# A four-layer fp32 block on one core: modulation summed on ScalarE and GpSimd, low-rank products in rounded parts, a new order at the recurrence's start

### What is the reference?

```python
ada = (c @ w_ada[l] + b_ada[l])[:, None, :]
sh1, sc1, gt1, sh2, sc2, gt2 = jnp.split(ada, 6, axis=-1)
h = rms_norm(x, norm1_w[l]) * (1.0 + sc1) + sh1
proj = h @ w_in[l]
...
w_log = -jax.nn.softplus(-(w0 + jnp.tanh(w_low) @ w2).astype(f32)) - 0.5
a = jax.nn.sigmoid((a0 + a_low @ a2).astype(f32))
g = jax.nn.sigmoid(g_low) @ g2
...
x = x + gt1 * ((g_att * y_att + g_rwkv * y_rwkv) @ w_o[l])
h = rms_norm(x, norm2_w[l]) * (1.0 + sc2) + sh2
x = x + gt2 * conv_ffn(h, w_up[l], conv_w[l], conv_b[l], w_down[l])
return rms_norm(x, norm_f_w)
```

### What does the change do?

There are three parts. First, a half-block of the modulation is multiplied by `c` on ScalarE (four pieces of 256 columns, in place) and added up on GpSimd; for each block TensorE only sums `ada_part` over partitions, by two matmuls with a column of ones, and VectorE adds the bias. The rows' DMA and the transpose in the merge are gone. Second, for tiles 1 to 7 of the recurrence `w2`, `a2` and `g2` and their inputs are split into rounded and remaining parts by ScalarE and GpSimd, loaded twice or more where parts are stacked over partitions, and multiplied as fp32r. Third, attention's last division comes behind the recurrence's first VectorE steps, the key of tile 1 is made earlier, tile 0 takes bank 0 where later tiles take bank 5 (`five(i)`, `keep_banks`, `arriving`), and TensorE makes tile 1's value product before it starts to solve tile 0.

```diff
-            ring.append((("w2a2", i), [(0, 0, None, w2[:, c]), (LOW, 0, None, a2[:, c])], None))
+            ring.append((("w2a2", i), [(p0, at, None, w[:, c]) for at, w in ((0, w2), (P, a2)) for p0 in (0, LOW)], None))
             for j in (IN_K, IN_R, IN_V) if i else ():
                 rwkv_in(i, j)
-            ring.append((("g2", i), [(0, 0, None, g2[0:P, c]), (P - 32, P, None, g2[P:GATE_LOW, c])], None))
+            ring.append((("g2", i), [(0, 0, None, g2[0:P, c])] + [(p0, P, None, g2[P:GATE_LOW, c]) for p0 in range(0, P, 32)], None))
...
-    def ada_half_pe(self, n, b):
-
-        key = ("ada", n)
-        self.T.wait_ge(*self.loaded(key))
+    def ada_half_act(self, n):
+
+        raw = self.raw_of(("ada", n))
+        self.A.wait_ge(*self.loaded(("ada", n)))
+        for g in range(4):
+            rows = raw[:, g * ADA:(g + 1) * ADA]
+            self.A.activation(rows, rows, ACT.Copy, bias=0.0, scale=self.col("c", n % 2 * 4 + g)
+                              ).then_inc(*self.S.ada_scaled(*((n,) if g == 3 else ())))
+
+    def ada_half_pool(self, n):
+
+        G, S_, block = self.G, self.S, n // 2
+        part, raw = self.ada_part[:, block % 2, :], self.raw_of(("ada", n))
+        two, four = raw[:, 0:2 * ADA], raw[:, 2 * ADA:4 * ADA]
+        G.wait_ge(*S_.ada_scaled.at(n))
+        G.tensor_tensor(two, two, four, ALU.add).then_inc(*S_.ada_used(n, "two"))
+        G.wait_ge(*S_.ada_used.at(n, "two"))
+        if n % 2 == 0:
+            if block >= 2:
+                G.wait_ge(*S_.ada_row.at("turn", block - 2))
+            G.tensor_tensor(part, two[:, 0:ADA], two[:, ADA:], ALU.add).then_inc(*S_.ada_used("ada", n))
+        else:
+            G.tensor_tensor(part, part, two[:, 0:ADA], ALU.add).then_inc(*S_.ada_used(n, "one"))
+            G.wait_ge(*S_.ada_used.at(n, "one"))
+            G.tensor_tensor(part, part, two[:, ADA:], ALU.add).then_inc(*S_.ada_used("ada", n))
+
+    def ada_turn_pe(self, block, b):
+
+        self.T.wait_ge(*self.S.ada_used.at("ada", 2 * block + 1))
         self.empty(b)
...
-        raw = self.raw_of(key)
-        for g in range(4):
-            ins = self.mm(self.bank[b][32 * g:32 * g + 32, 0:ADA], self.c_wide[:, n % 2 * 4 + g, :],
-                          raw[:, g * ADA:(g + 1) * ADA], True, True)
-        ins.then_inc(*self.S.plain_used(*key))
-        self.emptied[b] = (self.S.dve_ada, ("half", n))
-
...
-    def ada_half_dve(self, n, b):
-        V, S_ = self.V, self.S
-        part = self.ada_part[:, n // 2 % 2, :]
-        V.wait_ge(*S_.plain_used.at("ada", n))
...
-            V.wait_ge(*self.own("dve"))
-            ins = V.tensor_tensor(part, part, self.bank[b][:, 0:ADA], ALU.add)
-        else:
-            ins = V.tensor_copy(part, self.bank[b][:, 0:ADA])
-        ins.then_inc(*S_.dve_ada("half", n))
...
-    def ada_keep(self, block):
...
         for u in range(2):
-            self.Y.dma_start(self.ada_rows[2 * block + u:P:32, :], self.ada_part[0:P:32, block % 2, u * P:(u + 1) * P]
-                             ).then_inc(*self.S.ada_kept(*((block,) if u else ())))
...
-    def ada_turn_pe(self, b):
...
+            ins = self.mm(self.bank[b][:, u:u + 1], self.ada_part[:, block % 2, u * P:(u + 1) * P], self.ones[:, 0:1],
+                          u == 0, u == 1)
+        ins.then_inc(*self.S.ada_row("turn", block))
+        self.emptied[b] = (self.S.dve_ada, ("column", "of", block))
+
+    def ada_turn_dve(self, block, b):
+        n = 2 * DT + 2 * block
+        self.V.wait_ge(*self.S.ada_row.at("turn", block))
+        self.V.tensor_tensor(self.mod[:, n:n + 2], self.bank[b][:, 0:2], self.cols("b_ada", 2, n),
+                             ALU.add).then_inc(*self.S.dve_ada("column", "of", block))
...
-        return [(n, 8 * (pair - 1) + n if pair and n < 8 else None, 6 + (n + pair) % 2) for n in range(9)]
+        turns = {3: 0, 5: 1, 7: 2, 8: 3}
+        return [(n, 4 * (pair - 1) + turns[n] if pair and n in turns else None, 6 + (n + pair) % 2) for n in range(9)]
 
...
-                if half is not None:
-                    self.ada_half_pe(half, 13 - b)
+                if turn is not None:
+                    self.ada_turn_pe(turn, 13 - b)
                     yield
...
     def att_project_act(self, pair):
-        for n, half, b in self.att_beside(pair):
+        for n, turn, b in self.att_beside(pair):
             if n < 8 and (pair or n):
                 self.round_unit(("qkv", pair, n + 1))
-            for _ in range(3 if half is None else 4):
+            for _ in range(3 if turn is None else 4):
                 yield
             if n % 3 == 2:
                 self.A.wait_ge(*self.S.product.at("qkv", pair, n))
                 self.att_coming(self.A.copy, pair, n, b).then_inc(*self.S.act_att("coming", pair, n))
+            if pair and n < 8:
...
         for n in range(9):
             if pair or n >= 2:
                 self.lower_unit(("qkv", pair, n))
+            if pair and n < 8:
+                self.ada_half_pool(8 * (pair - 1) + n)
...
-        first, halves = 8 * (PAIRS_ATT - 1), ((0,), (1, 2), (3,), (4,), (5,), (6, 7))
-        return [(key, tuple(first + n for n in halves[m]), 6 + (m + PAIRS_ATT) % 2) for m, key in enumerate(units)]
+        return [(key, 6 + (m + PAIRS_ATT) % 2) for m, key in enumerate(units)]
+
+    HALVES_BESIDE = ((0, 1), (2, 3), (4, 5), (6, 7), (), ())
+    TURNS_BESIDE = ((), (0,), (1,), (2,), (), (3,))
+
+    def halves_beside(self, m):
+        return [8 * (PAIRS_ATT - 1) + n for n in self.HALVES_BESIDE[m]]
+
+    def turns_beside(self, m):
+        return [4 * (PAIRS_ATT - 1) + n for n in self.TURNS_BESIDE[m]]
...
-                if m < len(halves):
-                    self.ada_half_pe(halves[m], 13 - b)
+                if m == 1:
+                    for block in self.turns_beside(place):
+                        self.ada_turn_pe(block, 13 - b)
                     yield
...
-        units = [key for key, _, _ in self.beside()]
-        for m, (key, halves, b) in enumerate(self.beside()):
+        units = [key for key, _ in self.beside()]
+        for m, (key, b) in enumerate(self.beside()):
             self.round_unit(units[m + 1] if m + 1 < len(units) else ("rwkv", 1, IN_K))
-            for _ in range(4 + len(halves)):
+            for _ in range(5):
                 yield
+            for half in self.halves_beside(m):
+                self.ada_half_act(half)
...
             run(weave((self.att_mix_dve(i), 1), (self.att_project_dve(i + 1), 3)))
         run(weave((self.att_mix_dve(PAIRS_ATT - 1), 1), (self.beside_dve(), 2)))
-        self.att_divided_dve(PAIRS_ATT - 1)
         self.end("dve", "attention")
 
...
-        for key, _, _ in self.beside():
+        for m, (key, _) in enumerate(self.beside()):
             self.lower_unit(key)
+            for half in self.halves_beside(m):
+                self.ada_half_pool(half)
...
-        for q in range(4):
+        if i:
+            T.wait_ge(*S_.rank_lowered.at("w2a2", i))
+            high, lower = R.rank_high[:, 0, :], R.rank_lower[:, 0, :]
+            self.mm(self.bank[one][:], high[:, 0:P], R.decay_low[:], True, False)
+            self.mm(self.bank[two][:], high[:, P:2 * P], R.rate_low[:], True, False)
+            decay = self.mm(self.bank[one][:], lower[0:LOW, 0:P], R.decay_low[0:LOW, :], False, True)
+            rate = self.mm(self.bank[two][:], lower[LOW:P, P:2 * P], R.rate_low[LOW:P, :], False, True)
+        for q in range(0 if i else 4):
...
-            rate = self.mm(self.bank[two][:, cols], raw[LOW:2 * LOW, 0:P], R.low[LOW:2 * LOW, cols], q == 0, q == 3)
+            rate = self.mm(self.bank[two][:, cols], raw[LOW:2 * LOW, P:2 * P], R.low[LOW:2 * LOW, cols], q == 0, q == 3)
...
-        return (5, 3) if i else (2, 3)
+        return ((2, 3), (0, 3))[i] if i < 2 else (5, 3)
 
     @staticmethod
     def square_bank(i):
+        return 5 if i > 1 else 0
...
+    @staticmethod
+    def five(i):
         return 5 if i else 0
...
+    def rank_round_act(self, what, i):
+
+        A, S_, R = self.A, self.S, self.rw
+        key, n = (what, i), ("w2a2", "g2").index(what)
+        A.wait_ge(*self.loaded(key))
+        if i > 1:
+            A.wait_ge(*S_.plain_used.at(what, i - 1))
+        A.copy(R.rank_high[:, n, :], self.raw_of(key)[:, 0:2 * P]).then_inc(*S_.rank_rounded(*key))
+
+    def rank_lower_pool(self, what, i):
+
+        G, S_, R = self.G, self.S, self.rw
+        key, n = (what, i), ("w2a2", "g2").index(what)
+        third = slice(2 * 32, 3 * 32)
+        G.wait_ge(*S_.rank_rounded.at(*key))
+        if n == 0:
+            G.tensor_tensor(R.rank_lower[:, n, :], self.raw_of(key)[:, 0:2 * P], R.rank_high[:, n, :].bitcast(F32),
+                            ALU.subtract).then_inc(*S_.rank_lowered(*key))
+        else:
+            G.tensor_tensor(R.rank_lower[:, n, 0:P], self.raw_of(key)[:, 0:P], R.rank_high[:, n, 0:P].bitcast(F32),
+                            ALU.subtract).then_inc(*S_.rank_lowered())
```

(153 more changed lines are left out.)

20 lines of the change are left out of this document (removed).

### What did one profiled run look like?

How to read it: one execution, slowest core, us unless ns; L and a number is a source line. 1 busy time by engine, 2 the same in 40 slices (tenths; PEclk the granted TensorE clock), 3 DMA queues, 4 the chain that set the end, 5 groups by cost and what they waited for, 6 DMA issues and landing times.

```text
span 2370.8 us, 33767 instructions
## 1 busy us (share of the span) xinstructions
PE 2288.2 (97%) x14267; PEld 1820.4 (77%) x14267; DVE 1469.9 (62%) x1824; ACT 698.2 (29%) x868; POOL 881.4 (37%) x418
## 2 busy tenths in 40 slices
PE   6999998899999999899999999999999999999998
PEld 4777775677767787688888788888888888888887
DVE  5234445687775514676665588788844468888633
ACT  3122223344334322322222322322222333222212
POOL 4322221111111444444444344444444434444442
PEclk8999999999999999999999999999999999999999
DMA  6434341122132243233333233333332322333331
GB/s 237 141 111 130 116 125 51 42 57 48 39 70 53 63 138 93 66 95 98 98 112 98 67 101 99 98 96 97 103 102 85 105 80 84 103 98 97 109 95 56
DMA packets 412296, 222.64 MB, mean 94 GB/s; under 512 B 33951, under 2 KB 409714, under 8 KB 410866
## 3 DMA queue, kind: packets, MB, share of 16 engines
q1 hardware_dynamic: 385762, 207.40, 30.2%
q10 hardware_dynamic: 26384, 13.08, 2.0%
HBM read 214.61 MB, written 5.77 MB: 93 GB/s over the span
## 4 chain that ended last, share of the span: by engine, by line
PE 88%; DVE 6%; ACT 2%; DMA 2%; POOL 1%; issue 1%; SPq 1%; DVEq 0%; ACTq 0%; POOLq 0%
PE bank L312 87%; PE bank L315 1%; SPq L1548 1%; DMA rw_sixteen<-inverses 0%; DMA inverses<-rw_solved 0%; DMA w_raw<-in_w_att_out 0%; DVE h_low L2132 0%; DVE g_c L2417 0%; POOL w_low L308 0%; ACT w_high L301 0%; DVE sq L1041 0%; DVE rw_keep L1514 0%; DVE rw_terms L1600 0%; DVE sq L566 0%; POOL mg_r_low L2141 0%
## 5 line engine op out<-in xcount | busy, mean ns | idle before, releaser
L308 POOL TENSOR_TENSOR w_low<-w_raw,w_high 128x1024 fp32r<-128x1024 f32 (+1 forms) x331 | 848.5, 2565 | 1434.7 <-ACT w_high L301 1434.7
L312 PE MATMUL bank<-h_high,w_high 128*128 128x512 f32 x2008 | 808.0, 402 | 19.4 <-DVE h_low L2313 8.9
L312 PE MATMUL bank<-h_low,w_high 128*128 128x512 f32 x2008 | 785.9, 391 | 0.0
L301 ACT CAST w_high<-w_raw 128x1024 fp32r<-128x1024 f32 (+1 forms) x331 | 358.9, 1084 | 899.9 <-PE bank L312 890.2
L312 PE MATMUL bank<-h_high,w_low 128*128 128x512 f32 x2008 | 511.7, 394 | 0.0
L312 PEld LDWEIGHTS bank<-h_high,w_high 128*128 128x128 f32 x2008 | 378.6, 189 | 123.2 <-issue 27.3
L312 PEld LDWEIGHTS bank<-h_high,w_low 128*128 128x128 f32 x2008 | 376.7, 189 | 84.9 <-issue 5.3
L312 PEld LDWEIGHTS bank<-h_low,w_high 128*128 128x128 f32 x2008 | 379.1, 189 | 78.4 <-issue 4.3
L312 PE MATMUL bank<-g_high,w_high 128*128 128x512 f32 x352 | 137.2, 390 | 2.3 <-ACT g_c L2396 2.3
L312 PE MATMUL bank<-g_low,w_high 128*128 128x512 f32 x352 | 137.0, 389 | 0.0
L2210 DVE TENSOR_TENSOR x_res<-bank,x_res 128x512 f32<-128x512 f32 x32 | 22.0, 689 | 162.3 <-PE bank L312 162.2
(11 more groups left out here) (384 smaller groups left out, 2759.7 us busy)
## 6 DMA issues: line engine op xcount, KB each, us to landing
w_raw<-in_w_in SPq DMA_DIRECT2D x56, 512.0 KB, 4.8
w_raw<-in_w_up SPq DMA_DIRECT2D x44, 512.0 KB, 3.8
w_raw<-in_w_ffn_gate SPq DMA_DIRECT2D x44, 512.0 KB, 3.8
w_raw<-in_w_ffn_up SPq DMA_DIRECT2D x44, 512.0 KB, 3.8
w_raw<-in_w_ffn_down SPq DMA_DIRECT2D x32, 704.0 KB, 4.6
w_raw<-in_w_ada SPq DMA_DIRECT2D x32, 512.0 KB, 3.7
w_raw<-in_w_in ACTq DMA_DIRECT2D x23, 512.0 KB, 4.0
w_raw<-in_w_down SPq DMA_DIRECT2D x16, 704.0 KB, 4.7
```

The lines of the kernel that those rows point to most:

```text
L301: self.A.copy(self.w_high[:, u % SPLIT_SLOTS, 0:k * P], self.raw_of(key)[:, 0:k * P]).then_inc(*self.S.rounded(*key))
L308: self.G.tensor_tensor(self.w_low[:, slot, 0:k * P], self.raw_of(key)[:, 0:k * P], self.w_high[:, slot, 0:k * P].bitcast(F32), ALU.subtrac ...
L312: return self.T.matmul(out, lhsT, rhs, start=start, stop=stop, skip_group_check=True)
```

### How fast was the old version?

| what | before |
|---|---|
| median of 3 runs | 2374.29 us |
| the profiled execution | 2372.0 us |
| its span in the profile | 2370.8 us |
| busy share PE, PEld, DVE, ACT, POOL | 97%, 77%, 62%, 29%, 37% |
| mean granted TensorE clock | 0.988 |
| PE busy in 60:360 us | 298.45 of 300 us, clock 1.00 |
| PE busy in 360:400 us | 33.69 of 40 us, clock 0.96 |
| PE busy in 400:440 us | 28.78 of 40 us, clock 0.78 |
| last division of attention on DVE (L1041, L1044) | 398.79 to 403.58 us, 3.35 + 1.41 us |
| rounding of a unit on ACT (L301), 128x1024 | 1084 ns each, 331 of them |

### What happened to the run time?

Run time went up by 0.71%.

The changed kernel takes 2390.58 us, median of 4 runs (2389.62 to 2393.72), against 2374.36 us before: a ratio of 1.0071, 95% interval 1.0059 to 1.0083, 16.2 us slower. 2348 us was forecast. The two profiled executions lie further apart than the medians, 21.7 us in span, because the one of the changed kernel is the slowest of its four runs.

A forecast was written before the change was run, and what follows sets the result against it. The prediction took TensorE to bound the kernel where the change acts. Its terms summed as 2374.3 - 14 - 7.5 - 4.8 - 2.5 - 3 + 6 = 2348 us, range 2332 to 2366.

The forecast's parts named there:

- TensorE bounds attention: In attention, nearly every stretch is full of matmuls, so what leaves TensorE's queue there shortens the run.
- 14 us net leave TensorE by the modulation: 32 half-blocks at 0.67 us, together 21 us, give way to 16 sums over partitions, 7 us together: 14 us off.
- Low parts over a microsecond late at two units a pair, 6 us in all: Where ScalarE also waits for the product, GpSimd's half, queued ahead, may delay the next unit's low part: 6 us charged.
- 7.5 us from the gate's four rounded matmuls: For seven tiles, the gate's two fp32 matmuls become four rounded ones, 2.10 us before, about 1.0 after: 7.5 us off.
- 7.3 us from the recurrence's start (4.8 for the division, 2.5 for the key): Putting off attention's last division takes 4.8 us from TensorE's 8.8 us wait; the earlier key halves another wait, 2.5 us.
- 3 us from a steadier clock: The clock granted at 0.78 between 400 and 440 us should recover somewhat with fewer gaps: 3 us off.
- The way to the other side: Low parts 1.3 us late at 32 halves, plus splits delaying the recurrence: 2387 us; slower by over 0.2% given 0.07.

### Why was the prediction wrong?

The main cause of the measured outcome is the place of the modulation's half-blocks in GpSimd's queue. Each half's adds stood ahead of the next weight unit's low part (the remainder that TensorE needs for its third pass), and the half waited for ScalarE, which for two units a pair waited for TensorE. TensorE so waited 21.5 us for low parts where it had waited 0.8, and a wait of 1.77 us was followed by a stretch granted at 0.51, in which eight matmuls spanned 3.40 us instead of 2.00. With GpSimd's queue alone turned round, low part first, the same work took 2362.79 us instead of 2390.58, and the waits for low parts fell to 0.7 us.

The prediction's terms, one by one:

- **TensorE bounds attention.** Right: 298.45 of 300 us were busy before, and with the waits for low parts gone the same work took 27.8 us less.
- **14 us net leave TensorE by the modulation.** Near: the matmuls' busy time fell from 20.4 to 8.6 us. It was no gain, because the halves' way through the other engines cost more: the modulation's part alone took 2397.47 us, 23.3 us slower, where this term and the next together made it 8 us faster.
- **Low parts over a microsecond late at two units a pair, 6 us in all.** This is the step that failed most: 6 us were charged, and turning GpSimd's queue round gave back 27.8. The mechanism and the six places were right; each wait was 1.75 to 2.63 us, 13 us in all, and at four of the six the eight matmuls behind it took 3.13 to 3.40 us. A seventh wait beside the last pair, where two halves stood together ahead of a low part, was 7.6 us alone. The prediction priced a half by GpSimd's 2.4 us of work, which was right (though from a mean over two widths; 1024 columns alone took 2.40 us, not 2.57). It left out that GpSimd had sat idle 8.63 us before that work while the low part could have been made, and the lower clock behind a wait.
- **7.5 us from the gate's four rounded matmuls.** Failed: nothing of it shows in the time. The gate did shrink (about 1.1 us against 2.1 a tile). But with the rounded rank products and the new order added to the new modulation the time fell by 6.9 us (2397.47 to 2390.58), and the new order alone had given 6.4, which by difference leaves about nothing for the rank products. In their place came waits: 15.9 us for the inverses instead of 3.2, where with the new order alone it was 8.5. In the kernel before, put in alone, the rank products even lost 9.7 us. Their stacked copies raise the loads that ScalarE issues from 4 to 9 a tile, ahead of the next unit's load. With each weight loaded once that kernel was 4.1 us faster than before, so there the further loads cost some 14 us over seven tiles. The prediction did not count the loads at all.
- **7.3 us from the recurrence's start (4.8 for the division, 2.5 for the key).** The size was right, the path only in part: that order alone gained 6.4 us. Both waits went whole, 8.8 and 4.8 us, but 3.4 us for another step of VectorE and 5.2 us for the first inverses came instead. That the rest came near the forecast is partly luck.
- **3 us from a steadier clock.** Wrong way: the mean granted clock fell from 0.988 to 0.980. With the low part first it was 0.985, so the new waits made a part of the fall.
- **The way to the other side** named late low parts at all 32 halves and 2387 us. The time came near that figure by another way, with seven late parts instead of 32, longer waits and the lower clock behind them.

What stays open: the three parts alone add up to 26.6 us (23.3, 9.7 and -6.4), and together they cost 16.2. In the profiles the recurrence from the first to the last use of the inverses takes 325 us before the change and 323 us in the changed kernel, but 332 us with the old modulation put back, with the same code in it, and 335 us with the rank products alone. So the loss by the further loads shows beside the old modulation and not beside the new one. In the changed kernel issuing the three further gate loads took 1.40 us, and in some tiles 2.1 to 2.4 us where the old modulation or the rank products alone were run; with the rank products alone this makes some 4 us over the tiles, too little for the difference. Why was not found. Open too is why the changed kernel, even with the low part first, was only 11.3 us faster than before, where 26 us were forecast; 5.3 us of waits for the sums over partitions and 16.4 us for the inverses were left in it.

### What carries over to other kernels?

When work moves from the bounding engine to engines with room, look at the order of their queues before adding up their busy time: work that waits for the bounding engine must not stand ahead of work that the bounding engine waits for. A half-idle engine is late all the same if the head of its queue waits, as GpSimd's did for 8.63 us here. And count the loads that a new layout adds, with the queue that issues them and what they are issued ahead of.

### What did the runs show that was not expected?

Five further loads a tile of 16 to 32 KB each, 112 KB together (three of 16.0 and two of 32.0 by the list of loads), cost some 14 us over seven tiles when the rank products were put alone into the kernel before: 2384.79 us with them, 2369.7 without. An issue of such a load took 0.44 to 0.62 us on ScalarE's queue in the median, and in the tile looked at nine of them in a row held the next unit's load 6.3 us behind the inverses instead of 2.6. In the changed kernel, with the same nine loads, no such loss shows. The Trainium skill, "DMA: Bandwidth & Descriptors", section "Issuing engines are not separate DMA queues", says that the sequencer's time to start a DMA is usually small relative to the DMA itself. The trace agrees for a single load, which landed 2.0 to 2.2 us after its issue in the median; a row of nine on the queue that also had the next unit's load to start was not small. Whether the queue or the traffic did the harm is not shown.
